# The first head's query and scores by block, and its first eight experts released ahead of the rest

## The diff under test

The load of tile 10 is planned ahead of the second tile of w_out. Its six sums are placed in pairs between the steps that make x for the first token block. The first head's query is made as two parts of one 128-column block each, with the wait for the second half of the transposed x put in the middle of a block's products. Of the first head's 16 best sums the first eight are found, decoded and written, with a signal of their own on which slots 0 to 7 wait; the other eight are found and decoded after. Ahead of the first slot, 8 steps of the further selection are made instead of 21. The products of blocks 2 and 3 of that query tile follow as one part.

```diff
@@ -355,10 +355,10 @@
         plan_ada(8, 0)
         plan_ada(9, 3)
         wout.append(plan(A["w_out"], 0, 0, 0))
+        plan_ada(10, 4)
+        ada[10].load_after = ((TE, ("used", win[4].index)),)
         wout.append(plan(A["w_out"], 0, 512, 1))
         wq[0] = plan(A["w_query"], 0, 0, 2)
-        plan_ada(10, 4)
-        ada[10].load_after = ((TE, ("used", win[4].index)),)
         wq[3] = plan(A["w_query"], 0, 1536, 2)
         plan_ada(11, 0)
         for j in (11,):
@@ -803,10 +803,13 @@
             do.wout_part(1, 0, groups[1, 0], 0, range(2, 4))
             turned1(at(7))
             copy1()
+            do.ada_rows(10, 0, 2)
             close_rows(9)
             wout_rest(0, 0)
+            do.ada_rows(10, 2, 2)
             do.x1_piece(0, groups[0, 0], 0, ("tm", wout[0].index, 0))
             wout_rest(1, 0)
+            do.ada_rows(10, 4, 2)
             do.x1_piece(1, groups[1, 0], 0, ("tm", wout[1].index, 0))
             wout_group(0, 1, at(6))
             wout_group(1, 1, at(7), range(0, 2))
@@ -815,30 +818,51 @@
             x1_turned(0)
 
 
-            def query(t, j, parts=1, blocks=4):
-
-                n = 4 // parts
-                for p in range(parts):
-                    i0, place = p * n, len(o.queries) % 2
-                    before = o.queries[-2] if len(o.queries) > 1 else None
+            class Part:
+
+
+                def __init__(self, t, j, p, i0, n):
+                    self.a, self.place = (t, j, p, i0, n), len(o.queries) % 2
+                    self.before = o.queries[-2] if len(o.queries) > 1 else None
                     o.queries.append(("score", t, j, p))
-                    u = bank()
-                    o.filling.add(u[0])
-                    for i in range(i0, i0 + n, blocks):
-                        for k in range(i, min(i + blocks, i0 + n)):
-                            do.query_product(t, j, k, u)
-                        yield
-                    if t and p == parts - 1 and j in (0, 3):
+                    self.u = bank()
+                    o.filling.add(self.u[0])
+
+                def products(self, blocks, ks=range(8)):
+                    t, j, p, i0, n = self.a
+                    for k in blocks:
+                        do.query_product(t, j, k, self.u, ks)
+
+                def copy(self):
+                    t, j, p, i0, n = self.a
+                    if t and i0 + n == 4 and j in (0, 3):
                         close_tile(wq[j])
-                    do.query_copy(t, j, p, i0, n, u, QT[place], before)
-                    o.filling.discard(u[0])
+                    do.query_copy(t, j, p, i0, n, self.u, QT[self.place], self.before)
+                    o.filling.discard(self.u[0])
+
+                def score(self):
+                    t, j, p, i0, n = self.a
+                    self.u = bank()
+                    do.score(t, j, p, i0, n, self.u, QT[self.place])
+
+                def score_copy(self):
+                    t, j, p, i0, n = self.a
+                    do.score_copy(t, j, p, i0, n, self.u)
+                    for i in range(i0, i0 + n):
+                        o.scores[t, 4 * j + i] = ("scores", t, j, p)
+
+            def query(t, j, p=0, i0=0, n=4, blocks=4):
+
+                part = Part(t, j, p, i0, n)
+                for i in range(i0, i0 + n, blocks):
+                    part.products(range(i, min(i + blocks, i0 + n)))
                     yield
-                    u = bank()
-                    do.score(t, j, p, i0, n, u, QT[place])
-                    yield
-                    do.score_copy(t, j, p, i0, n, u)
-                    o.scores[t, j] = ("scores", t, j, p)
-                    yield
+                part.copy()
+                yield
+                part.score()
+                yield
+                part.score_copy()
+                yield
 
             def top16(src, vals, idx, after=None):
                 for i in range(5):
@@ -846,26 +870,33 @@
 
             chosen_heads, gated_heads = set(), set()
 
+            def decode(t, c, h0, n, names):
+
+                for i in range(4):
+                    yield lambda i=i: do.pick_places(i, c)
+                for s in range(2):
+                    for i in range(3):
+                        yield lambda s=s, i=i: do.pick_half(s, i, c, h0, n)
+                yield lambda: do.pick_expert(c)
+                yield lambda: do.pick_put(t, c, names)
+
             def choose(t, h0, n):
-                while (t, (h0 + n - 1) // 2) not in o.scores:
+                while (t, 2 * (h0 + n) - 1) not in o.scores:
                     yield lambda: None
                 for h in range(2 * h0, 2 * h0 + 2 * n):
-                    yield from top16(score_place(t, h), HV[:, h, :], HI[:, h, :], o.scores[t, h // 4])
+                    yield from top16(score_place(t, h), HV[:, h, :], HI[:, h, :], o.scores[t, h])
                 yield lambda: do.pick_indices(h0, n)
                 yield lambda: do.pick_sums(h0, n)
                 for h in range(n):
-                    yield from top16(cand2[:, h, :], TV[:, h0 + h, :], TP[:, h0 + h, :])
-                for i in range(4):
-                    yield lambda i=i: do.pick_places(i, h0, n)
-                for s in range(2):
-                    for i in range(3):
-                        yield lambda s=s, i=i: do.pick_half(s, i, h0, n)
-                yield lambda: do.pick_expert(h0, n)
-
-                def put():
-                    do.pick_put(t, h0, n)
-                    chosen_heads.update((t, h) for h in range(h0, h0 + n))
-                yield put
+                    steps = top16(cand2[:, h, :], TV[:, h0 + h, :], TP[:, h0 + h, :])
+                    if (t, h0) == (0, 0):
+                        yield next(steps)
+                        yield next(steps)
+                        yield from decode(t, slice(0, 8), h0, n, [("chosen", 0, 0, "first")])
+                    yield from steps
+                heads = range(h0, h0 + n)
+                yield from decode(t, slice(8 if (t, h0) == (0, 0) else 16 * h0, 16 * (h0 + n)), h0, n, [("chosen", t, h) for h in heads])
+                yield lambda: chosen_heads.update((t, h) for h in heads)
 
             def gates(t, h0, h1):
                 for i in range(3):
@@ -899,10 +930,17 @@
                         if (t, h) == (1, 4):
                             yield from late_rows(11)
 
-            do.ada_rows(10, 0, ROWS_BY_VECTOR[10])
-            first_query = query(0, 0, 2, 2)
-            for _ in range(4):
-                next(first_query)
+            part0, part1 = Part(0, 0, 0, 0, 1), Part(0, 0, 1, 1, 1)
+            part0.products([0])
+            part0.copy()
+            part1.products([1], range(0, 4))
+            part0.score()
+            part0.score_copy()
+            part1.products([1], range(4, 8))
+            part1.copy()
+            part1.score()
+            part1.score_copy()
+            first_query = query(0, 0, 2, 2, 2)
             rows_u = bank()
             do.ada_rows_product(10, rows_u)
             close_tile(ada[10])
@@ -997,7 +1035,7 @@
                     beside[n].append(lambda steps=steps: next(steps))
             next(heads)
             choice = choices()
-            for _ in range(21):
+            for _ in range(8):
                 next(choice)()
 
             do.experts_begin()
@@ -1643,19 +1681,26 @@
             do.sb_first, do.sb_second, do.sb_third = sb_first, sb_second, sb_third
             do.fox_scores, do.fox_turned, do.fox_values = fox_scores, fox_turned, fox_values
 
-            def query_product(t, j, i, u):
-                for name, s in ((("xt", "x1", t, 0), SE), (("xt", "x1", t, 1), VE)):
-                    pe.wait_ge(s, name)
-                if j in (0, 3):
-                    pe.wait_ge(TILE[wq[j].s], ("tile", wq[j].index))
-                else:
-                    pe.wait_ge(ONE[f"wq{j}a"], "here")
-                    pe.wait_ge(ONE[f"wq{j}b"], "here")
-                freed(u)
+            def query_product(t, j, i, u, ks=range(8)):
                 names = [("query", t, j, i)]
                 if t and i == 3:
                     names.append(("used", wq[j].index) if j in (0, 3) else ("query used", j))
-                mm(PS[u[0]][:, block(i)], [(query_rows(j, k)[:, block(i)], XT[:, k, block(t)]) for k in range(8)], *names)
+                for k in ks:
+                    if k == 0:
+                        pe.wait_ge(SE, ("xt", "x1", t, 0))
+                        if j in (0, 3):
+                            pe.wait_ge(TILE[wq[j].s], ("tile", wq[j].index))
+                        else:
+                            pe.wait_ge(ONE[f"wq{j}a"], "here")
+                            pe.wait_ge(ONE[f"wq{j}b"], "here")
+                        freed(u)
+                    if k == 4:
+                        pe.wait_ge(VE, ("xt", "x1", t, 1))
+                    w, x = query_rows(j, k)[:, block(i)], XT[:, k, block(t)]
+                    if k < 7:
```

(30 more changed lines are left out.)

## The computation

```python
def peer_layer(h, w_query, sub_keys, expert_down, expert_up):
    ...
    query = (ht @ w_query).reshape(t, PEER_HEADS, 2, PEER_HALF)
    sub_scores = jnp.einsum('thpd,hpkd->thpk', query, sub_keys, ...)
    half_vals, half_idx = lax.top_k(sub_scores, PEER_TOPK)
    cand = (half_vals[:, :, 0, :, None] + half_vals[:, :, 1, None, :]).reshape(t, PEER_HEADS, 256)
    top_vals, top_pos = lax.top_k(cand, PEER_TOPK)
    i1 = jnp.take_along_axis(half_idx[:, :, 0, :], top_pos // PEER_TOPK, axis=-1)
    i2 = jnp.take_along_axis(half_idx[:, :, 1, :], top_pos % PEER_TOPK, axis=-1)
    experts = i1 * PEER_N_KEYS + i2
    gates = jax.nn.softmax(top_vals, axis=-1)
    # per block of 128 tokens xb, experts eb, gates gb:
    u = expert_down[eb]
    act = gelu(einsum('td,thkd->thk', xb, u)) * gb
    return einsum('thk,thkd->td', act, expert_up[eb])
```

## The kernel as it stood

| what | value |
|---|---|
| median of three timed runs | 1529.21 us |
| the profiled execution's time | 1528.2 us |
| its span in the trace | 1526.4 us |
| granted TensorE clock, mean | 0.975 |
| TensorE busy | 1346.8 us (88%) |
| VectorE busy | 1074.8 us (70%) |
| ScalarE busy | 535.6 us (35%) |
| GpSimd busy | 385.7 us (25%) |
| chain that ended last | PE 56%, DMA 21%, DVE 15%, ACT 4% |
| gathers of experts (L2815) | 256, first at 205.9 us, last at 865.7 us |
| median time from a gather's issue to its landing | 12.6 us |

### Profiler output for the unedited kernel

The page is one execution under the profiler, slowest core; times in us unless marked ns, Lnnn a source line. Parts: engine busy times, 40 slices in busy tenths (PEclk is TensorE's granted clock), DMA queues, the critical chain, the costliest instruction groups (busy, mean ns, idle before and its releaser), DMA issues.

```text
span 1526.4 us, 17353 instructions
## 1 busy us (share of the span) xinstructions
PE 1346.8 (88%) x6358; PEld 947.8 (62%) x6358; DVE 1074.8 (70%) x2017; ACT 535.6 (35%) x1037; POOL 385.7 (25%) x337
## 2 busy tenths in 40 slices
PE   5999979799998777777877799889999999999997
PEld 5877555356554323322323268869888788788896
DVE  6677678767787788888555576577656679776664
ACT  2443227332222212213211154525444255454440
POOL 1100024344353455454443202101111033001110
PEclk8899989999999899999999999999999999999999
DMA  9665669999999999999999993335455443455540
GB/s 364 245 220 209 232 246 376 392 413 418 419 421 416 421 421 420 410 406 421 421 423 421 385 338 137 111 136 195 169 201 186 169 151 126 144 187 204 182 166 28
DMA packets 116662, 433.18 MB, mean 284 GB/s; under 512 B 6865, under 2 KB 7121, under 8 KB 83553
## 3 DMA queue, kind: packets, MB, share of 16 engines
q0 software_dynamic: 36864, 268.45, 42.8%
q1 hardware_dynamic: 79424, 162.51, 30.0%
q10 hardware_dynamic: 288, 1.11, 0.2%
HBM read 431.00 MB, written 1.05 MB: 283 GB/s over the span
## 4 chain that ended last, share of the span: by engine, by line
PE 56%; DMA 21%; DVE 15%; ACT 4%; issue 2%; POOL 1%; SPq 1%; DVEq 0%; another core or an unknown queue 0%; ACTq 0%; POOLq 0%
PE PS L1465 33%; DMA EB<-in_experts,EI 18%; PE PS L1681 6%; PE PS L1682 5%; DVE EB L2536 4%; PE PS L1450 3%; PE PS L1448 2%; PE PS L1461 1%; DVE WL L2206 1%; DMA W<-in_w_ada 1%; PE PS L1525 1%; PE PS L1696 1%; POOL EB L2815 1%; ACT BIG L2017 1%; DVE LNV L2238 1%
## 5 line engine op out<-in xcount | busy, mean ns | idle before, releaser
L2815 POOL DMA_INDIRECT EB<-in_experts,EI x256 | 290.8, 1136 | 512.7 <-PE PS L1682 336.0
L2536 DVE CUSTOM_DVE_ANT_0 EB<-EB,Y 128x1024 f32<-128x1024 f32 x256 | 312.9, 1224 | 111.3 <-DMA EB<-in_experts,EI 110.7
L1681 PE MATMUL PS<-EB,BIG 128*128 128x512 f32 x512 | 280.6, 631 | 120.0 <-ACT BIG L2017 119.3
L2206 DVE TENSOR_TENSOR WL<-W,WH 128x1024 fp32r<-128x1024 f32 x216 | 280.5, 1347 | 92.0 <-ACT WH L1839 89.5
L1682 PE MATMUL PS<-EB,BIG 128*128 128x512 f32 x512 | 270.0, 609 | 0.0
L1681 PEld LDWEIGHTS PS<-EB,BIG 128*128 128x128 f32 x512 | 91.1, 196 | 256.8 <-ACT BIG L2017 185.1
L1839 ACT ACTIVATE WH<-W 128x1024 fp32r<-128x1024 f32 x216 | 213.5, 1048 | 75.8 <-PE PS L1461 70.0
L1465 PE MATMUL PS<-XH,WH 128*128 128x256 f32 x736 | 212.1, 288 | 4.2 <-ACT BIG L1863 1.8
L1465 PE MATMUL PS<-XL,WH 128*128 128x256 f32 x736 | 207.4, 282 | 0.0
L1465 PE MATMUL PS<-XH,WL 128*128 128x256 f32 x644 | 181.7, 282 | 0.0
L1682 PEld LDWEIGHTS PS<-EB,BIG 128*128 128x128 f32 x512 | 100.5, 196 | 128.6 <-issue 128.6
(11 more groups left out here) (350 smaller groups left out, 1816.7 us busy)
## 6 DMA issues: line engine op xcount, KB each, us to landing
W<-in_ffn_w SPq DMA_DIRECT2D x32, 2048.0 KB, 8.7
W<-in_w_ada SPq DMA_DIRECT2D x12, 2048.0 KB, 14.0
W<-in_w_in SPq DMA_DIRECT2D x6, 2048.0 KB, 14.7
W<-in_hy_w_in SPq DMA_DIRECT2D x6, 2048.0 KB, 11.6
W<-in_gla_w_in SPq DMA_DIRECT2D x6, 2048.0 KB, 7.8
W<-in_w_out SPq DMA_DIRECT2D x2, 2048.0 KB, 8.3
W<-in_w_query SPq DMA_DIRECT2D x2, 2048.0 KB, 21.5
W<-in_w_query SPq DMA_DIRECT2D x4, 1024.0 KB, 6.1
```

The lines of the kernel that those rows point to most:

```text
L1681: e.matmul(PS[u[0][0]][:, :], DG[i], rows_up[:, 1024:1536], start=start, stop=stop)
L2206: e.tensor_tensor(tile.lo[:, k, :], tile.w[:, k, :], tile.hi[:, k, :].bitcast(F32), ALU.subtract).then_inc(*VE.up(("lo", tile.index, n)))
L2536: e.tensor_tensor_reduce(out=u, in0=u, in1=Y[:, s // 128, :], scale=1.0, scalar=0.0, op0=ALU.mult, op1=ALU.add, accum_out=dots[:, s:s + 1] ...
L2815: e.indirect_dma_start(out=EBUF[i], out_offset=None, in_=A["experts"][:, :], in_offset=bass.IndirectOffsetOnAxis(ap=EI[:, t, j:j + 1], axi ...
```

## Timing with the edit

Run time stayed within half a per cent, up by 0.42%.

Seven executions of each kernel: before 1527.86 us median (1524.63 to 1530.77), changed 1532.22 us (1531.17 to 1537.95). The medians lie 4.4 us apart. The ratio of the times is estimated from the single executions and not from the two medians; it is 1.0042, with a 95% interval of 1.0024 to 1.0060: the change made the kernel slower. The profiled execution of the changed kernel took 1532.19 us, its span is 1530.4 us, and the granted TensorE clock is 0.973 on average.

A forecast was written before the change was run, and what follows sets the result against it. DMA queues were taken to set the expert stage's pace; terms of 2.5, 1.6 and about 0.9 us summed to 5.0 us, 4.4 surviving, giving 1524.8 us, between 1522.5 and 1528.6 us.

The forecast's parts named there:

- the DMA queues set the pace of the expert stage: Expert stage, 420 to 880 us: queues busy for a share of 1.00 at 414 GB/s, their bytes untouched by the change.
- The first gather: End of the chain yielding the first expert numbers: near 200.9 us instead of 205.91 us, with the whole stage following earlier.
- three terms: Ahead of the first gather: query by block 2.5 us, eight first 1.6 us, half-width decoding about 0.9 us; sum 5.0 us.
- VectorE's first MAX8: Start of selection after transposed x: one block of products instead of two brings it from 194.08 to about 191.5 us.
- Not waiting for the second eight: From MATCH_REPLACE8 at 199.44 us to decoding at 201.02 us: the first eight no longer wait these 1.6 us.
- The decoding at half width: Decoding before the first gather: its six wide steps at half width give about 0.9 us more.
- Tile 10's six sums: Modulation tile's 4.4 us on VectorE fit into some 2 us waits before pieces of x; moving them shortens nothing by itself.
- 4.4 of the 5.0 us would survive: Behind the first gather: some lost as the eighth waits at 223.91 us for a buffer, hanging on the first expert's product.
- the thirteen deferred steps: Selection steps moved behind the dots: VectorE gets to the dots earlier because they now follow; no size given.
- the way to the other side: Deferred steps and attention head hold first products, queues dry before eighth gather, slots stall on head 1: 1530.5 us; slower 0.05.

The follow-up runs named there:

- the repaired kernel: Changed kernel, still 8 selection steps ahead, with three selection steps in each of slots 0 to 19 instead of nine in four slots; 1523.77 us, ratio 0.9964.

## Review

### Why the prediction was wrong

Forecast were 1524.8 us and a gain; measured was 1532.22 us against 1527.86 us, 4.4 us more, with a ratio of 1.0042 (1.0024 to 1.0060).

The main cause: making 8 instead of 21 selection steps ahead of the first slot moves the expert numbers of heads 2 and 3 from slot 26 behind the multiply of slot 31, the last whose rows are gathered; GpSimd waits 19.80 us for them, the DMA queues run dry (nothing moves from 288 to 295 us), and 4.2 MB that the kernel before moved from 280 to 300 us are moved later, which is 10.1 us at 414 GB/s. It is shown from both sides. The unchanged kernel with this one number set to 8 took 1535.09 us against 1528.79 us, a ratio of 1.0032, with a wait of 21.04 us at the same slot. The changed kernel with the same steps laid closer together in slots 0 to 19 took 1523.77 us against the same 1528.79 us, a ratio of 0.9964, and gathered slot 32 at 283.26 instead of 298.19 us. In all five traces this gather starts 0.77 or 0.78 us after the end of the CAST that writes the numbers.

Point by point:

- That the DMA queues set the pace of the expert stage was right: their share is 1.00 from 420 to 880 us before and after, and the lag of the changed kernel's gathers, 1.6 us at slot 48, was 2.3 us at slot 255.
- The first gather was forecast at 200.9 us and came at 200.94 us, and its three terms hold one by one. VectorE's first MAX8 (the start of the selection) was forecast 2.5 us sooner and came 2.71 us sooner, at 191.37 us. Not waiting for the second eight was put at 1.6 us; the time from the first MAX8 to the decoding fell from 6.94 to 5.50 us, by 1.44 us. (The row at 199.44 us that the 1.6 us start from is the value load ahead of MATCH_REPLACE8.) The decoding at half width was put at 0.9 us; the time from its start to the first gather fell from 4.89 to 4.07 us, by 0.82 us.
- Tile 10's six sums on VectorE were forecast to fit into its waits ahead of the pieces of x. They did: two took 1.54 us and left 0.45 us of the 2.02 us.
- That 4.4 of the 5.0 us would survive the wait for the first buffer was too low for that place. The eighth gather came 6.23 us sooner and the twelfth 7.66 us, because the deferred steps let VectorE reach its first multiply sooner, at 208.01 us instead of 213.81 us. With 21 steps ahead again and the rest of the change kept, the first multiply was at 214.80 us, the ninth gather only 0.8 us sooner, and the time 1526.9 us against 1528.79 us, with no difference in its interval. The unchanged kernel with 8 steps ahead shows this alone: its ninth gather came 2.9 us sooner.
- The step that failed is the one that took the thirteen deferred steps for free. The prediction said that VectorE gets to the dots (the multiplies) earlier since the steps "now follow them", and left the possible loss to a single sentence, as the way to the other side: queues dry before the eighth gather and slots stalled on head 1, at 1530.5 us. That time is near the measured one by luck, for neither of the two happened. The prediction never counted the steps against the slot whose numbers they make. The count needs no trace: nine steps in four slots are 72 by slot 31, and the numbers of heads 2 and 3 are the 82nd step, which leaves 74 behind the first 8. Head 1's numbers were no trouble (written at 237.87 us, with the gather of slot 16 at 240.61 us); those of heads 2 and 3 were two steps short.
- VectorE's mean share of 70% says nothing against this, since the mean hides the stretch: from 280.78 to 297.41 us VectorE had no gap, and the numbers waited for the multiplies and the other operations that the program had put ahead of them. That the place in the order decides, and not the amount of work, is shown by the kernel that has the same steps laid closer together. The Trainium skill ("PSUM — Partial Sum Buffer", section "Engine vs sequencer instructions") says that the queues of ScalarE, VectorE and GpSimd are strict FIFO. The traces agree: the CAST that wrote the numbers started at 297.23 us, behind the multiply at 291.79 us, and the gather behind it at 298.19 us.

What stays open: the last gather is 2.32 us late, but the span of the profiled execution is 4.0 us longer. The rest, 1.7 us, comes behind the last gather, where nothing was changed. From the last gather to the end the five profiled executions took 660.7 us (before), 662.4 (changed), 662.6 (21 steps ahead), 663.9 (three steps a slot) and 664.6 (before with 8); what sets these apart wasn't followed. Nor was it settled why the repaired kernel keeps a lead of only 2.6 us at the last gather of the 4.6 us that it had at slot 11; the timed median is 5.0 us under that of the kernel before, but its profiled execution was the slowest of the five (1528.93 us), so its trace does not show where the 5.0 us lie.

### What to carry to other kernels

When steps are moved from in front of a loop into it, count them against the first iteration that needs their result: a schedule that is two steps short, or one, loses far more than these steps (10.1 us of transfers here for two), since the forced steps stand behind the last item that is in flight. Where a stage is bound by DMA, as here, an earlier start keeps its worth only as long as the queues do not run dry, so look in the new schedule for the next place where an issue waits for a computed index. And a change that loses is worth splitting before it is dropped: here the earlier first gather came as planned, and a different spacing of the same steps turned a ratio of 1.0042 into one of 0.9964.

### What the runs showed that was not expected

- A longer wait of GpSimd for slot 32 was not a loss by itself. In the changed kernel with 21 steps ahead again the numbers of heads 2 and 3 came in slot 27 instead of 26, and GpSimd waited 8.26 us where it had waited 4.19 us before. Yet the queues' share from 280 to 300 us was 0.92 against 0.95, and the lead over the kernel before was 1.03 us at slot 31 and 1.26 us at slot 255. The 19.80 us wait of the changed kernel outlasted what the queues held, and the share fell to 0.47.
- After the dry stretch six gathers (slots 32 to 37) go out at intervals of about 1.24 us, from 298.19 to 304.40 us, and the first of them has to land before VectorE goes on at 303.70 us, after 6.29 us without work. GpSimd's issuing caught up, the queues did not. Their rate from 300 to 420 us was 413 GB/s, the same as before. The Trainium skill ("DMA: Bandwidth & Descriptors", section "Where 436 GB/s comes from") states a ceiling of 435.2 GB/s for the 16 ports, and puts the HBM side at about 358 GB/s for a core, half of what one stack gives. The changed kernel's windows with a share of 1.00 or 1.01 lie at 405 to 422 GB/s: under the ceiling of the ports, and over the 358 GB/s, with one core at work. Here the measurement decides.
